# Expert 0's tokens from one-hot products with X, or from a gather and transposes

## What was changed

For expert 0 of each layer there is no gather and no transpose any more. A product of a tile of X (128 tokens by 128 of the width, as the stationary operand) with the marks of that tile gives, summed over the 8 tiles, one turned block of expert 0's tokens. Eight blocks by eight tiles are 64 such products. The first block is made together with the list, the others lie between the products with weights, one block ahead. Banks 4 and 6 take the blocks in turn, bank 7 takes the list, and ScalarE copies each block to `xs` by itself. The marks of expert 1 wait until the last block is made, as they go into the same tile. The filler before the list goes from `keep(16)` to `keep(21)`, and `keep(24)` goes. All counts of gathers and turned tokens go down by one. The diff, cut to its core:

```diff
@@ tensor @@
-            keep(16)
-            list_tensor(pe, 0, ps[4])
-            keep(24)
-            pe.wait_ge(picked.sem, 2)
+            keep(21)
...
+            def first_expert():
+
+                for b in range(KD):
+                    bank = ps[4 + 2 * (b % 2)][:, 0:P]
+                    for t in range(NT):
+                        if b == 0:
+                            pe.wait_ge(marked[0].sem, t + 1)
+                        m = pe.matmul(bank, X[:, t, b * P:(b + 1) * P], chosen[:, t, :], start=t == 0, stop=t == NT - 1)
+                        if b == 0:
+                            n = pe.matmul(ps[7][:, 0:NE + 1], chosen[:, t, :], aff[:, t, :], start=t == 0, stop=t == NT - 1)
+                    m.then_inc(*first_rows.up())
+                    if b == 0:
+                        n.then_inc(*listed[0].up())
+                    else:
+                        pe.wait_ge(first_copied.sem, b)
+                        multiply(0, b - 1, xs, ps[0:2])
+                pe.wait_ge(first_copied.sem, KD)
+                multiply(0, KD - 1, xs, ps[0:2])
...
             def eight_products(e):
 
-                if e < NE - 1:
-                    pe.wait_ge(x_even.sem, e + 1)
-                    pe.wait_ge(x_odd.sem, e + 1)
-                for d in range(EARLY if e == NE - 1 else 0, KD):
-                    multiply(e, d, xs, ps[0:2])
+                if e == 0:
+                    first_expert()
+                else:
+                    if e < NE - 1:
+                        pe.wait_ge(x_even.sem, e)
+                        pe.wait_ge(x_odd.sem, e)
+                    for d in range(EARLY if e == NE - 1 else 0, KD):
+                        multiply(e, d, xs, ps[0:2])
...
-            turn_tokens(0)
@@ scalar @@
+            def copy_first_rows():
+                for b in range(KD):
+                    ac.wait_ge(first_rows.sem, b + 1)
+                    ac.activation(xs[:, b * P:(b + 1) * P], ps[4 + 2 * (b % 2)][:, 0:P], ACT.Copy).then_inc(*first_copied.up())
...
-            copy_tokens(0)
+            copy_first_rows()
             scaled_rows()
@@ vector, choose_vector @@
             for t in range(NT):
                 if x:
                     ve.wait_ge(listed[x - 1].sem, 1)
+                    ve.wait_ge(first_rows.sem, KD)
                 ve.tensor_scalar(chosen[:, t, :], places[:, :], rank[:, x, t:t + 1], None, ALU.is_equal).then_inc(*marked[x].up())
@@ vector @@
             choose_vector(ve, 0)
-            pick_vector(ve, 0, ps[4])
+            pick_vector(ve, 0, ps[7])
@@ gpsimd @@
             gp.wait_ge(*rows_out)
-            gp.wait_ge(picked.sem, 2)
-            gather(0)
             for e in range(NE - 1):
                 if e < SEVEN[0]:
-                    gp.wait_ge(x_turned.sem, e + 1)
+                    if e:
+                        gp.wait_ge(x_turned.sem, e)
                     gp.wait_ge(picked.sem, 2 * min(e + 2, FAST + 1))
                     gather(e + 1)
```

More of the change, by code:

```diff
@@ L4259, in moe @@
         x_turned, x_even, x_odd = (st.sem(n) for n in ("x_turned", "x_even", "x_odd"))
+        first_rows, first_copied = st.sem("first_rows"), st.sem("first_rows_copied")
         used, sig, acted, h_turned, h_even, h_odd, y_even, y_odd = (st.sem(n) for n in (
@@ L4365, in sync @@
                     if i == 16 and e == SEVEN[0]:
-                        sp.wait_ge(gathered.sem, 16 * (e + 1))
+                        sp.wait_ge(gathered.sem, 16 * e)
                     load(e, i)
@@ L4451, in tensor @@
                 spread_tensor(pe, 1, t)
-            keep(16)
-            list_tensor(pe, 0, ps[4])
-            keep(24)
-            pe.wait_ge(picked.sem, 2)
+            keep(21)
             def turn_tokens(e):
-                pe.wait_ge(gathered.sem, 16 * (e + 1))
+                pe.wait_ge(gathered.sem, 16 * e)
                 for b in range(KD):
@@ L4586, in tensor @@
                     if e + 2 < NE:
-                        pe.wait_ge(x_even.sem, e + 2)
-                        pe.wait_ge(x_odd.sem, e + 2)
+                        pe.wait_ge(x_even.sem, e + 1)
+                        pe.wait_ge(x_odd.sem, e + 1)
                         turn_tokens(e + 2)
@@ L4650, in scaled_rows @@
                     ac.dma_start(y_rows[t * P:(t + 1) * P, :], x).then_inc(*y_out[t % 4].up(16))
+            def copy_first_rows():
+                for b in range(KD):
+                    ac.wait_ge(first_rows.sem, b + 1)
+                    ac.activation(xs[:, b * P:(b + 1) * P], ps[4 + 2 * (b % 2)][:, 0:P], ACT.Copy).then_inc(*first_copied.up())
             def copy_tokens(e):
-                ac.wait_ge(x_turned.sem, e + 1)
+                ac.wait_ge(x_turned.sem, e)
                 if e in SEVEN[:2] and e % 2 == 0:
@@ L4656, in copy_tokens @@
                 ac.activation(tokens_of(e)[:, 0:512], ps[4][:, :], ACT.Copy).then_inc(*x_even.up())
-                if e == 0 or e >= SEVEN[0]:
+                if e >= SEVEN[0]:
                     ac.activation(tokens_of(e)[:, 512:1024], ps[5][:, :], ACT.Copy).then_inc(*x_odd.up())
@@ L4852, in copy_tokens @@
             def copy_tokens(e):
-                ve.wait_ge(x_turned.sem, e + 1)
+                ve.wait_ge(x_turned.sem, e)
                 ve.tensor_copy(xs[:, 512:1024], ps[5][:, :]).then_inc(*x_odd.up())
@@ L5018, in vector @@
             ve.wait_ge(used.sem, used_at(NE - 1, SLABS))
-            ve.wait_ge(gathered.sem, 16 * (NE + 1))
+            ve.wait_ge(gathered.sem, 16 * NE)
             for h in range(2):
@@ L5045, in sum_tokens @@
                                       for r in range(2) for right in range(2))
-                gp.wait_ge(x_even.sem, e + 1)
-                gp.wait_ge(x_odd.sem, e + 1)
+                gp.wait_ge(x_even.sem, e)
+                gp.wait_ge(x_odd.sem, e)
                 if e > SEVEN[0]:
@@ L5067, in gpsimd @@
                 if e == SEVEN[0]:
-                    gp.wait_ge(x_turned.sem, e + 2)
+                    gp.wait_ge(x_turned.sem, e + 1)
                     gather(e + 2)
@@ L5073, in gpsimd @@
                 if SEVEN[0] < e + ahead < NE:
-                    gp.wait_ge(x_turned.sem, e + ahead)
+                    gp.wait_ge(x_turned.sem, e + ahead - 1)
                     gather(e + ahead)
@@ L5084, in gpsimd @@
                                       None, compute_op=ALU.add).then_inc(*scattered.up(16))
-            gp.wait_ge(x_turned.sem, NE)
+            gp.wait_ge(x_turned.sem, NE - 1)
             gp.wait_ge(scattered.sem, 16 * (NE - 1))
```

## What the kernel has to compute

```python
def expert_choice_moe(x, w_router, w_gate_up, w_down):
    cap = CAPACITY_FACTOR * S // N_EXPERTS          # 128 tokens for each of 16 experts
    aff = jax.nn.softmax((x @ w_router).astype(jnp.float32), axis=-1)
    gates, idx = lax.top_k(jnp.swapaxes(aff, 1, 2), cap)
    xs = x[bi, idx]
    g, u = jnp.split(jnp.einsum('becd,edf->becf', xs, w_gate_up), 2, axis=-1)
    out = jnp.einsum('becf,efd->becd', jax.nn.silu(g) * u, w_down) * gates[..., None].astype(x.dtype)
    return jnp.zeros_like(x).at[bi, idx].add(out)
```

## Baseline

| | |
|---|---|
| median of 3 runs | 3790.05 us (3788.32 to 3791.39) |
| the profiled execution | 3784.77 us, span in the trace 3783.0 us, mean granted clock 0.996 |
| busy: PE, PEld, DVE, ACT, POOL | 3672.0, 1970.6, 2225.8, 1109.2, 569.9 us |
| transfers | 574.70 MB, mean 152 GB/s over the span |

### Profiler output for the unedited kernel

How to read it: one execution, slowest core, us unless ns; L and a number is a source line. 1 busy time by engine, 2 the same in 40 slices (tenths; PEclk the granted TensorE clock), 3 DMA queues, 4 the chain that set the end, 5 groups by cost and what they waited for, 6 DMA issues and landing times. The chain is left out here.

```text
span 3783.0 us, 63933 instructions
## 1 busy us (share of the span) xinstructions
PE 3672.0 (97%) x26708; PEld 1970.6 (52%) x26708; DVE 2225.8 (59%) x3869; ACT 1109.2 (29%) x2364; POOL 569.9 (15%) x709
## 2 busy tenths in 40 slices
PE   8999999999999999999989999998999999999997
PEld 5565856767586745545554433435444454333333
DVE  2233334676666645356677756664577788666664
ACT  2343313344343311046630111113344430111113
POOL 3242001111011022100001111110132201111110
PEclk9999999999999999999999999999999999999999
DMA  5101101000001052210069999996211259999996
GB/s 115 29 29 42 30 20 55 19 13 20 24 9 46 4 189 62 45 34 18 15 242 341 352 333 346 345 327 244 57 45 45 89 216 349 348 345 337 345 332 221
DMA packets 268110, 574.70 MB, mean 152 GB/s; under 512 B 49280, under 2 KB 124704, under 8 KB 267824
## 3 DMA queue, kind: packets, MB, share of 16 engines
q1 hardware_dynamic: 252560, 521.33, 39.0%
q0 software_dynamic: 9504, 34.61, 4.0%
q10 hardware_dynamic: 5760, 14.68, 1.0%
HBM read 522.32 MB, written 48.23 MB: 151 GB/s over the span
## 5 line engine op out<-in xcount | busy, mean ns | idle before, releaser
L4474 PE MATMUL bank<-ring,m_hidden_T 128*128 128x512 f32 x1024 | 449.5, 595 | 3.7 <-issue 2.2
L4474 PEld LDWEIGHTS bank<-ring,m_hidden_T 128*128 128x128 f32 x1024 | 191.4, 190 | 235.0 <-issue 230.5
L4488 PE MATMUL bank<-ring,m_chosen 128*64 128x512 f32 x832 | 188.7, 595 | 4.0 <-POOL m_chosen L5054 4.0
L4488 PE MATMUL bank<-X,m_chosen 128*64 128x512 f32 x832 | 187.3, 592 | 0.0
L4894 DVE TENSOR_TENSOR m_junk<-bank,m_junk 128x512 f32<-128x512 f32 x26 | 18.0, 691 | 264.5 <-PE bank L4488 264.5
L4474 PE MATMUL bank<-ring,m_picked_T 128*128 128x512 f32 x384 | 167.9, 593 | 4.4 <-ACT m_picked_T L4656 2.4
L1683 PE MATMUL bank<-hnT,first_block 128*128 128x320 f32 (+3 forms) x512 | 167.7, 478 | 0.7 <-PEq L104 0.7
L4669 ACT ACTIVATE m_hidden<-m_junk 128x512 f32<-128x512 f32 x26 | 16.4, 632 | 444.3 <-DVE m_junk L4908 444.3
L4488 PEld LDWEIGHTS bank<-ring,m_chosen 128*64 128x64 f32 x832 | 57.4, 137 | 127.9 <-issue 122.2
L1683 PEld LDWEIGHTS bank<-hnT,first_block 128*128 128x128 f32 x512 | 94.5, 190 | 54.4 <-issue 11.7
L4871 DVE TENSOR_TENSOR X<-ring 128x1024 f32<-128x1024 f32 x104 | 122.4, 1218 | 0.0
(11 more groups left out here) (685 smaller groups left out, 7679.2 us busy)
## 6 DMA issues: line engine op xcount, KB each, us to landing
ring<-in_moe_w_gate_up SPq DMA_DIRECT2D x90, 2048.0 KB, 9.7
ring<-in_moe_w_down SPq DMA_DIRECT2D x256, 512.0 KB, 4.9
ring<-in_moe_w_gate_up SPq DMA_DIRECT2D x96, 512.0 KB, 9.0
m_second_ring<-in_moe_w_gate_up SPq DMA_DIRECT2D x14, 2048.0 KB, 12.6
first_block<-in_w_in SPq DMA_DIRECT2D x23, 512.0 KB, 4.0
w_block<-in_w_in SPq DMA_DIRECT2D x19, 512.0 KB, 4.2
mix<-X SPq DMA_DIRECT2D x16, 512.0 KB, 2.6
ring<-y_rows SPq DMA_DIRECT2D x16, 512.0 KB, 8.6
```

The source lines that it names most:

```text
L4474: m = pe.matmul(banks[j][:, :], lhsT[:, (i % 8) * P:(i % 8 + 1) * P], ring[:, i, j, :], start=i % 8 == 0, stop=i % 8 == KD - 1)
L4488: m = pe.matmul(bank[tok[half], :], tokens_(j), weights(j)[:, 512 * half:512 * half + 512], start=j == 0, stop=j == 3)
```

## On the chip

Change in run time: +0.56%.

The changed kernel takes 3808.26 us (median of 6 runs, 3807.16 to 3813.59) beside 3788.96 us for the kernel before in the same runs. The ratio is 1.0056, with a 95% interval of 1.0046 to 1.0067: 21 us slower, between 17 and 25. The profiled execution took 3811.73 us, its span is 3810.0 us.

The account below looks back on a forecast made before the run. TensorE's work and waits bound the expert stage, with weights following it. Layer costs 10.1 + 9.8 plus clock drops 2 x 1.3 gave 22.5 us, so 3812.5 us from a median of 3790.05; range 3800 to 3819 us.

Parts of the forecast that it names:

- Price of a one-hot product: TensorE's products of X with marks: 0.116 us an instruction, 0.232 a product, taken from the filler of the same form.
- the rival with faster short products: One-hot products run at seven tenths of the filler's 0.116 us an instruction; 3802 us in total; chance 0.04.
- TensorE's own path: From list start T to expert 0's eighth product: 5.2 us saved, 11.1 us of blocks added, net +6.0 us.
- The wait on VectorE: Expert 1's marks wait for all eight blocks until T + 27.2; TensorE stands 4.1 us, layer 0 is 10.1 us late.
- ScalarE, the step that missed: Later scaled copies of X, table load and sigmoid end at T + 43.0, 0.7 us before VectorE asks; cost nothing.
- the rival in which ScalarE becomes the bound: Slower scaled copies delay the sigmoid past VectorE's request, up to 3 us a layer; 3815 to 3819 us; chance 0.13.
- The rival in which VectorE's wait is covered: Slack in top search or gating leaves only TensorE's own +6.0 and +5.7 us; 3801.8 us; chance 0.08.
- The clock, a term that was mis-sized: TensorE's new 4.1 us idle stretch may drop its clock to half: 1.3 us a layer, bounds 0 and 1.7.
- Layer 1: Same course as layer 0, but the change costs 0.3 us less there: 9.8 us.
- The first slab: Expert 0's first weight slab comes free 3.3 us earlier; worth nothing, as nothing waits for the slabs.
- The faster rival: Expert 0's products are slab-paced, so blocks between them are free; first product 5.2 us earlier a layer, 3780 us; chance 0.03.

Follow-up runs that it names:

- e8: The changed kernel with expert 1's marks in another tile, scaled copies between block copies, and blocks 1 to 7 made twice: 3818.25 us, ratio 1.0089.
- e3: The changed kernel with expert 1's marks in the gathered tokens' tile and ScalarE's scaled copies of X between its block copies: 3794.41 us, ratio 1.0022.
- e2: The changed kernel with ScalarE's eight scaled copies of X put between its copies of the blocks; marks still wait: 3807.84 us, ratio 1.0059.
- e1: The changed kernel with expert 1's marks in the gathered tokens' tile, so VectorE no longer waits for the blocks: 3808.07 us, ratio 1.0056.
- e4: The changed kernel with 36 filler instructions on TensorE ahead of the hidden rows' transposes where it stands: 3803.12 us, ratio 1.0047.
- e6: The kernel before with blocks 0 and 1 from one-hot products during the gather, the other six from the gather: 3784.99 us, ratio 1.0002.
- e5: The kernel before with blocks 0 and 1 from one-hot products, VectorE's copies moved to ScalarE, and first gating one search round earlier: 3770.46 us, ratio 0.9965.

## Review

### Why the prediction was right

**The way and the size.** 3812.5 us was forecast, from a sum of 22.5 us; 3808.26 was measured, the ratio giving 21 us, 17 to 25. The main mechanism, VectorE's wait for the blocks, is the one that was foreseen, but two steps below were not right, and that the sum comes so near is in part luck. The forecast time is 4 us high: 1 us of it is the median of the kernel before, which went from 3790.05 to 3788.96 with more runs, the rest lies within what the runs vary by.

**Price of a one-hot product.** 0.116 us an instruction was taken, 0.111 measured (1.78/16). Block 7 ended at T + 26.6 for a forecast T + 27.1. e8 shows the price in the sum. The Trainium skill, "TensorE: Matmul & The Clock Gate", Part 2, gives about 0.081 for such pairs of load and product in a stream; this trace doesn't agree, for f32 with 128 columns, and the rival with faster short products falls by the same 0.111.

**TensorE's own path.** Forecast +6.0 us at the eighth product, measured +5.3. e3 has it alone.

**The wait on VectorE.** The marks of expert 1 were forecast at T + 27.2 and came at T + 26.8, the wait 8 us and 7.93, the transposes T + 45.1 and 44.8, the stand 4.1 and 4.4. That was as foreseen, and e2 shows that this wait is enough by itself.

**ScalarE, the step that missed.** It was put at nothing, with 0.7 us in hand. It had nothing in hand: the scaled copies took 14.6 us and not 13.7, as they waited longer for their own writes. In layer 0 it cost no time, since VectorE was late alike; in layer 1 it came last and cost some 0.4 us. So the rival in which ScalarE becomes the bound came true there, in small. The rival in which VectorE's wait is covered was priced at TensorE's own work alone, 3801.8 us. e1 is that case, and it took 3808: there are two covers, and both have to go.

**The clock, a term that was mis-sized.** 1.3 us a layer was taken, within 0 and 1.7. It was 2.5: in 5.1 of the 6.8 us at half clock there was work. The bound of 1.7 came from two stretches at half clock of 3.4 us, the only ones in the rows that followed a stand (the second begins at 2637.7, not at 2637.6). The new one was twice as long in both layers. e4 shows the term by itself, 2.4 a layer. The Trainium skill, "TensorE: Matmul & The Clock Gate", Part 1, says that idle time throttles the array back to half rate. The kernel after and e6 agree, where stands of 4.4 and 3.9 us were followed by half clock, and so does e4, where filler took the stand's place and the clock stayed at 1.00.

**Layer 1.** 9.8 us forecast to the transposes, 9.9 measured. Some 0.4 of that is ScalarE's, which the forecast had at nothing: without it, 9.5.

**A slip without weight.** The first slab was to come free 3.3 us earlier. By the forecast's own terms it is 5.2 (the first product starts at T + 5.6 instead of T + 10.7, and it did at T + 5.5), and 3.3 is the second slab's. Nothing waited for either.

By the traces the sum would be 12.1 + 12.3 = 24.4, above the 22.5 and inside the interval of the runs; the clock makes the difference. The faster rival, in which the short products hide between slab-paced ones, fell with e8.

### What to carry to other kernels

A transfer's latency replaced by products is a gain only for as many products as fit into the wait. Here 16 of the 64 did, in e5 (more than two blocks weren't tried), and in the changed kernel the rest was added to the busiest engine in full. When a tile or an engine's queue is held longer, look for everything that is queued behind it on each engine up to the next point where the busy engine joins: here two queues were ready at the same moment, and undoing either alone showed nothing. A stand of 4 us on TensorE cost more than its length, and filler in it is worth having when it can't be removed.

### What was not expected of the hardware

After stands of 4.4 and 4.7 us TensorE's clock was at half for 6.8 us in layer 0 and for 6.8 us in layer 1 too (3156.6 to 3163.4), though TensorE worked through most of it; after 3.9 us in e6 it was for 3.4 us, and 1.7 us were lost. Layer 1, the first and last stretch:

```profile
3156.00:3157.00 1.00, 0.00 (x0) 0.81 1.03 410
...
3163.00:3164.00 1.00, 1.00 (x3) 0.78 0.40 154
```

A GpSimd sum of 128 x 256 in SBUF took 3.93 us beside a row of VectorE's SBUF sums and 0.72 us with VectorE idle, and ended 0.6 us after the row did. That the two share something is read from these timelines, and wasn't tried by itself.
